# One wait per two row gathers in a mixture-of-experts layer that fetches rows by index

## The diff under test

The semaphores by which buffers are given back are halved: buffers 0 and 1 of a group share one, and buffers 2 and 3 another. GpSimd waits for a count of 2 and takes 2 away ahead of gather 0 and gather 2 of each kind, and doesn't wait ahead of gathers 1 and 3. The order of the gathers, the buffers and everything that is computed stay as they are.

```diff
--- before.py
+++ after.py
@@ -731,8 +731,8 @@
         b_exped = sem("b_exped")
         g_u = [sem(f"g_u{k}") for k in range(GS)]
         g_v = [[sem(f"g_v{q}{k}") for k in range(GS)] for q in range(2)]
-        g_ufree = [sem(f"g_ufree{k}") for k in range(GS)]
-        g_vfree = [[sem(f"g_vfree{q}{k}") for k in range(GS)] for q in range(2)]
+        g_ufree = [sem(f"g_ufree{k}") for k in range(GS // 2)]
+        g_vfree = [[sem(f"g_vfree{q}{k}") for k in range(GS // 2)] for q in range(2)]
         g_dots = sem("g_dots")
         g_gelu = sem("g_gelu")
         g_w = sem("g_w")
@@ -815,15 +815,17 @@
             @block.gpsimd
             def _(pool):
                 def u_row(e, s, k):
-                    pool.wait_ge(g_ufree[k], 1)
-                    pool.sem_inc(g_ufree[k], -1)
+                    if k % 2 == 0:
+                        pool.wait_ge(g_ufree[k // 2], 2)
+                        pool.sem_inc(g_ufree[k // 2], -2)
                     c = s * GS + k
                     pool.indirect_dma_start(U[:, k, :], None, expert_u[0],
                                             rows(ap=eidx[:, e, c:c + 1], axis=0)).then_inc(g_u[k], 16)
 
                 def v_row(e, s, k):
-                    pool.wait_ge(g_vfree[s % 2][k], 1)
-                    pool.sem_inc(g_vfree[s % 2][k], -1)
+                    if k % 2 == 0:
+                        pool.wait_ge(g_vfree[s % 2][k // 2], 2)
+                        pool.sem_inc(g_vfree[s % 2][k // 2], -2)
                     c = s * GS + k
                     pool.indirect_dma_start(V[:, s % 2, k, :], None, expert_v[0],
                                             rows(ap=eidx[:, e, c:c + 1], axis=0)).then_inc(g_v[s % 2][k], 16)
@@ -1108,12 +1110,12 @@
                             if k == 0 and n == 0:
                                 ins.then_inc(g_dfree, 1)
                         if k < GS - nv - 1 or not last_group:
-                            ins.then_inc(g_vfree[1 - par][k], 1)
+                            ins.then_inc(g_vfree[1 - par][k // 2], 1)
                         else:
                             ins.then_inc(s_pe, 1)
                             pe.wait_ge(s_pe, 1)
                             pe.sem_inc(s_pe, -1)
-                            pe.sem_inc(g_vfree[1 - par][k], 1)
+                            pe.sem_inc(g_vfree[1 - par][k // 2], 1)
                             pe.sem_inc(g_accps, 1)
 
                 def plain_steps(t, after_tile):
@@ -1265,7 +1267,7 @@
                 def gelu(par):
                     act.wait_ge(g_dots, 1)
                     act.sem_inc(g_dots, -1)
-                    act.sem_inc(g_ufree[GS - 1], 1)
+                    act.sem_inc(g_ufree[GS // 2 - 1], 1)
                     nc.scalar.activation(gl[:, par, :], dots[:, par, :], ACT.Gelu).then_inc(g_gelu, 1)
 
                 def root():
@@ -1703,14 +1705,14 @@
 
                 def dot_of(t, s, par, k):
 
-                    dot(t, s, par, k).then_inc(g_ufree[k] if k < GS - 1 else g_dots, 1)
+                    dot(t, s, par, k).then_inc(g_ufree[k // 2] if k < GS - 1 else g_dots, 1)
 
                 def add_of(t, hv, par, k, nv):
                     if k >= GS - nv:
                         add(t, hv, par, k).then_inc(s_dve, 1)
                         dve.wait_ge(s_dve, 1)
                         dve.sem_inc(s_dve, -1)
-                        dve.sem_inc(g_vfree[1 - par][k], 1)
+                        dve.sem_inc(g_vfree[1 - par][k // 2], 1)
 
                 def gather_a(t, s, hv, par, nv=2):
 
@@ -1785,9 +1787,9 @@
                 dve.sem_inc(b_pre_free, 1)
                 dve.sem_inc(b_h1n_free, 1)
                 for k in range(GS):
-                    dve.sem_inc(g_ufree[k], 1)
-                    dve.sem_inc(g_vfree[0][k], 1)
-                    dve.sem_inc(g_vfree[1][k], 1)
+                    dve.sem_inc(g_ufree[k // 2], 1)
+                    dve.sem_inc(g_vfree[0][k // 2], 1)
+                    dve.sem_inc(g_vfree[1][k // 2], 1)
                 dve.sem_inc(g_accfree, 1)
                 dve.sem_inc(g_indexfree, 1)
                 dve.wait_ge(b_load, 80)
```

## The program it belongs to

```python
def block(args):            # 128 tokens at a time
    xt, et, gt = args       # tokens, expert numbers (128x128), gates
    u = jnp.take(expert_u, et, axis=0)
    act = jax.nn.gelu(jnp.einsum('tkd,td->tk', u, xt), approximate=False) * gt
    return jnp.einsum('tk,tkd->td', act, jnp.take(expert_v, et, axis=0))
```

## Baseline

| | |
|---|---|
| device time, median of 3 runs | 4288.58 us (4285.54 to 4301.58) |
| the profiled execution: its span, first to last instruction | 4259.2 us |
| GpSimd busy in the span | 2327.8 us (55%) |
| VectorE busy in the span | 2667.4 us (63%) |
| TensorE busy in the span | 2704.8 us (64%) |
| moved by GpSimd's DMA queue | 1073.87 MB of 1173.06 MB |
| first and last gather of `expert_v` | 621.3 us, 4231.6 us |

### Its profile

One profiled execution on the slowest core, in us unless ns is written; L12 is line 12 of the kernel. 1 busy time (PEld: TensorE's weight loads), 2 busy tenths in 40 slices (PEclk: granted clock), 3 DMA queues, 4 the chain that ended last, 5 costly groups with the idle time before them and its releaser, 6 DMA issues. The chain is left out here.

```text
span 4259.2 us, 35969 instructions
## 1 busy us (share of the span) xinstructions
PE 2704.8 (64%) x9005; PEld 1506.8 (35%) x9005; DVE 2667.4 (63%) x5500; ACT 651.2 (15%) x1407; POOL 2327.8 (55%) x2070
## 2 busy tenths in 40 slices
PE   5997725675566756675567556665667556754444
PEld 2444523452243424352335234432335234522112
DVE  3121257677666867677657766676757766776665
ACT  2122102111211112111211121111211121111000
POOL 1000016566656666666556665666556665667775
PEclk9998767888687978787778878787878777887676
DMA  3224118898889888988888888988888888889997
GB/s 117 79 74 152 59 57 315 295 339 293 302 290 339 310 302 290 352 300 301 295 301 314 303 306 297 336 292 300 288 322 297 303 305 297 313 291 326 343 350 269
DMA packets 365753, 1173.06 MB, mean 275 GB/s; under 512 B 45313, under 2 KB 86354, under 8 KB 364498
## 3 DMA queue, kind: packets, MB, share of 16 engines
q0 software_dynamic: 294912, 1073.87, 70.0%
q1 hardware_dynamic: 66146, 80.86, 5.7%
q10 hardware_dynamic: 4464, 15.76, 1.0%
HBM read 1150.40 MB, written 19.96 MB: 275 GB/s over the span
## 5 line engine op out<-in xcount | busy, mean ns | idle before, releaser
L1105 PE MATMUL bank<-V,dg 128*128 128x512 f32 x2412 | 1414.5, 747 | 1175.7 <-PEq L1098 872.5
L1685 DVE CUSTOM_DVE_ANT_0 U<-U,h1c 128x1024 f32<-128x1024 f32 x1024 | 1251.9, 1226 | 900.0 <-DMA U<-in_expert_u,eidx 681.0
L828 POOL DMA_INDIRECT V<-in_expert_v,eidx x1024 | 1128.3, 1102 | 805.8 <-POOLq L819 494.7
L821 POOL DMA_INDIRECT U<-in_expert_u,eidx x1024 | 1186.1, 1158 | 491.6 <-issue 269.5
L1105 PEld LDWEIGHTS bank<-V,dg 128*128 128x128 f32 x2412 | 567.2, 245 | 1961.0 <-issue 1960.8
L1691 DVE SCALAR_TENSOR_TENSOR acc<-V,gl,acc 128x1024 f32<-128x1024 f32 x421 | 539.4, 1281 | 6.2 <-DVEq L1701 4.0
L834 POOL COPY eidx<-eidx_n 128x128 uint32<-128x128 uint32 x8 | 2.4, 297 | 568.7 <-POOLq L833 568.7
L1263 ACT ACTIVATE dg<-C,gl 128x128 f32<-128x128 f32 x603 | 201.9, 393 | 658.3 <-ACTq L1261 489.4
L425 PE MATMUL bank<-hT,wbuf 128*128 128x512 f32 x704 | 302.4, 592 | 0.0
L949 PE MATMUL bank<-arena,wq 128*128 128x128 f32 x2048 | 276.9, 295 | 33.2 <-issue 20.3
L1269 ACT ACTIVATE gl<-dots 128x4 f32<-128x4 f32 x256 | 52.6, 206 | 1529.1 <-ACTq L1267 1473.3
(11 more groups left out here) (248 smaller groups left out, 2348.9 us busy)
## 6 DMA issues: line engine op xcount, KB each, us to landing
arena<-in_w_out SPq DMA_DIRECT2D x56, 512.0 KB
U<-in_expert_u,eidx POOLq DMA_INDIRECT x1024
V<-in_expert_v,eidx POOLq DMA_INDIRECT x1024
proj_dram<-obuf ACTq DMA_DIRECT2D x21, 512.0 KB, 2.6
raw<-proj_dram SPq DMA_DIRECT2D x8, 1344.0 KB
wbuf<-in_w_in SPq DMA_DIRECT2D x18, 512.0 KB, 3.7
wq<-in_w_query SPq DMA_DIRECT2D x4, 2048.0 KB, 17.4
xin<-in_x SPq DMA_DIRECT2D x8, 512.0 KB, 5.1
```

What stands on the lines that cost most here:

```text
L821: pool.indirect_dma_start(U[:, k, :], None, expert_u[0], rows(ap=eidx[:, e, c:c + 1], axis=0)).then_inc(g_u[k], 16)
L828: pool.indirect_dma_start(V[:, s % 2, k, :], None, expert_v[0], rows(ap=eidx[:, e, c:c + 1], axis=0)).then_inc(g_v[s % 2][k], 16)
L1105: ins = nc.tensor.matmul(acc_ps[:, 512 * n:512 * n + 512], dg[:, 1 - par, k, :], V[:, 1 - par, k, 512 * n:512 * n + 512], start=first and ...
L1685: return nc.vector.tensor_tensor_reduce(out=U[:, k, :], in0=U[:, k, :], in1=h1c[:, :], scale=1.0, scalar=0.0, op0=ALU.mult, op1=ALU.add, a ...
```

## Timing with the edit

The edit cost 3.1% of the run time.

The changed kernel takes 4422.22 us (median of 4 runs, 4390.86 to 4424.6) beside 4287.06 us (4 runs, 4276.57 to 4301.58) of the kernel before: a ratio of 1.0313, 95% interval 1.0268 to 1.0359, or 3.1% slower. 4375 us was predicted, with a range of 4285 to 4475. The span of the profiled execution went from 4259.2 to 4422.8 us, by 163.6 us; the medians are 135.2 us apart, as the profiled execution of before was a little quicker than the timed ones. The lines of the changed kernel stand one or two further down than those of before (the V gather is L830 instead of L828, TensorE's sum L1107 instead of L1105).

A forecast was written before the change was run, and what follows sets the result against it. Row gathers were taken as the bound, DMA engines busy 0.86 to 0.89. Of 256 x 2 = 512 us delay most is absorbed, leaving 43 x 2 = 86 us over 4287.06 us: 4375 us predicted, range 4285 to 4475.

The forecast's parts named there:

- the sum, 86 us: Whole forecast slowdown: 43 groups, one in six, each ending 2 us later because the queue has run dry.
- What bounds the stage: Row gathers from about 620 us on: transfers nearly set the pace; the loss is time with no gather queued.
- Which pair costs: V gathers: holding the first until the second buffer is free costs TensorE's time for one buffer, about 3 us.
- How much later: Pair V0, V1 near 2040 us: about 3 us more, the wait for V1 vanishes, so some 2 us later.
- How often it is felt: Of 256 groups, one in six has a dry queue: 43 x 2 = 86 us; the rest is mostly absorbed.
- The path: In a group, gathers u1, v0 and those behind move by the pair's delay, some 2 us.
- It never lets a gather start earlier.: All paired gathers: the change only holds the first of each pair until the second buffer is free too.
- The saved waits and decrements: GpSimd: 1,024 waits and decrements taken off give next to nothing, as it is busy only 254 of 359 us.

## Review

### Why the prediction was right or wrong

The kernel takes 3.1% longer because GpSimd may not start the gather into V0 until TensorE has read V1 as well. With buffers V0 and V1 paired alone, and all else as before, it took 4413.57 us beside 4255.42 us (3.7% more); with only the U buffers paired it took 4216.99 us (0.8% less). The direction and the cause were predicted, and the time lay within the range; the sum, 86 us beside 135.2 us between the medians, was too small in one term, and one of its reasons isn't borne out.

- **What bounds the stage.** The prediction said that transfers nearly set the pace and that the loss is time with no gather queued. The rows agree: the DMA share fell from 0.86 to 0.83 in a middle stretch and from 0.89 to 0.85 in the last one, with the same 1,173 MB moved. With u1 issued ahead of v0 and nothing else changed it rose from 0.86 to 0.89 over the whole stretch of gathers, and the kernel was 2.7% faster.
- **Which pair costs.** It named V0 and V1, by TensorE's time for one buffer. That held. With both V pairs alone the loss is 3.9%, with V0 and V1 alone 3.7%; in the changed kernel GpSimd sat idle 682 us ahead of v0, 556 us before.
- **How much later.** It said some 2 us, from a step near 2040 us that follows a stall. At that step v0 began 7.54 us after the step's first dot product before and 9.73 us after it now, 2.2 us later; 1.6 us of that reached the next step's second dot product. The size was right, but its reason was not: it took 3 us for one more buffer, less a wait for V1 that goes away. There was hardly such a wait: GpSimd's idle time ahead of all v1 gathers was 87 us before and 82 after, and at this step 0.30 us both times. That it was 2.2 and not 3 us there is because TensorE's burst of two buffers took 5.96 us this time instead of 6.71 (granted clock 0.80 instead of 0.73 in ten microseconds of that step), so the agreement is in part luck.
- **How often it is felt: this term was mis-sized.** The prediction took one group of rows in six to have a dry queue, 43 x 2 = 86 us, and thought the rest absorbed. The span grew by 163.6 us, 0.64 us for each of the 256 groups instead of 0.34 us (by the medians 135.2 us, 0.53 us a group). The delay isn't confined to a few groups after a stall. By the means over the first seven tiles, 12 of the 32 groups of a tile took 1.4 to 2.6 us longer, from the first dot product to the next group's; one, group 11, took 4.0 us less, and the other 19 together 0.5 us more. So it is felt at three places in eight of a tile, not at one in six, and where it is felt it has about the size that was predicted. In the last tile, which has no other work between the groups, one of groups 3 to 30 (the first is group 0) took 12.16 us before on average and 13.05 us after, 0.9 us more, where GpSimd was busy only 254 of 359 us before and, by the prediction, should have caught up.
- **The path.** It said that u1, v0 and those behind move. VectorE's idle time ahead of its second dot product, that of u1, grew by 175 us (390 to 565), about as much as the span; ahead of the other three it grew by 24 us together. It isn't u1 as such: with u1 issued ahead of v0, pairing V0 and V1 still cost 3.5% beside the same order without the pair, and 103 us of the 128.5 us of extra idle time stood ahead of the third dot product. The program gives GpSimd its gathers in one order, so one that waits holds all that stand behind it, and the next one that VectorE needs is late. The V rows themselves were not what was missed: TensorE's one noted wait for them was 75.4 us before and 76.0 us after.
- **"It never lets a gather start earlier."** This is where a step failed in kind. It is true of a single wait, but not of the loop. Holding only u0 and u2 until their partners were free made the kernel 0.8% faster, and GpSimd's idle time ahead of v0 fell from 556 to 395 us. With the same hold and no wait saved it was 0.7% faster. The U half of the change was left out of the sum without a reason; alone it helped. Beside the V pairs that gain doesn't show: 4417.42 us with the V buffers paired alone, 4413.34 us with U and V both held by single waits, on one chip. So the omission changed the sum for this kernel by nothing that can be told apart.
- **The saved waits and decrements.** They were taken to give next to nothing. For the U buffers that was measured: 0.9927 with all the waits kept, 0.9918 with half of them. For the whole change the hold with every wait kept gave 1.0367 beside 1.0313, with overlapping intervals: whether the saved waits gave back anything up to 1% stays open.

Why the U hold helps isn't settled. The gain isn't ahead of the dot products (912 us idle there, 900 before). It stands in a few steps: by the means over the first seven tiles, step 24 of a tile (group 24, the first being 0) took 20.7 us before and 16.4 us with the U buffers paired, steps 10 and 11 together 35.1 and 31.6 us; that is 4.3 x 7 + 3.5 x 7 = 55 us, about the whole difference of the spans (49.7 us). In the changed kernel, with the V buffers paired too, step 24 took 22.2 us, and steps 10 and 11 together 33.5. In the kernel before, one such step 24 looks like this (gather v0 and the step's second dot product, which waited for its rows):

```profile
2337.39 0.97 POOL L828 DMA_INDIRECT V<-in_expert_v,eidx  x1 [8.95 <-POOLq L819]
...
2343.82 1.22 DVE L1685 CUSTOM_DVE_ANT_0 U<-U,h1c 128x1024 f32<-128x1024 f32 x1 [6.18 <-DMA U<-in_expert_u,eidx]
```

GpSimd stood 8.95 us ahead of v0, and the dot product then waited 6.18 us. With the U buffers paired the same step goes like this:

```profile
2313.02 0.93 POOL L829 DMA_INDIRECT V<-in_expert_v,eidx  x1 [1.41 <-POOLq L827]
...
2320.02 1.23 DVE L1686 CUSTOM_DVE_ANT_0 U<-U,h1c 128x1024 f32<-128x1024 f32 x1 [0.46 <-DMA U<-in_expert_u,eidx]
```

That the shifted times of the gathers let TensorE come to its sums of V at better moments is argued from this, not shown by a run of its own.

### What to carry to other kernels

Before waits are merged, ask who reads each buffer of the pair and when: sharing a semaphore holds the first transfer until the slower reader of both is done. Here that was one more TensorE buffer of about 3 us, which cost 3.7%, while pairing V2 and V3 as well, which mostly VectorE gives back, added nothing that showed (3.9%, with overlapping intervals). Where one engine issues all transfers in one order, a wait is paid by the next transfer behind it that a reader is short of; moving one gather that is needed soon ahead of the one that waits gave 2.7% here, and the 512 saved waits of the U buffers gave nothing that could be measured. That the issuing engine has idle time didn't absorb delays of 2 us here, in a loop whose transfers kept the DMA engines 0.86 to 0.89 busy.

### What the runs showed of the hardware that was not expected

GpSimd's gather instructions of 128 rows (512 KB) took 0.93 us at least and 1.09 to 1.17 us on average, by kernel and kind, with 0.30 us between two that wait for nothing. That gap was the same whether a wait and a decrement stood in it or not: 0.30 us ahead of u1 and v1 in the changed kernel, where both were gone, and 0.30 us ahead of the gathers that found their buffer free before. This fits with the U buffers' 512 saved waits, which didn't show (0.9918 with them saved, 0.9927 with all kept).
